# One row place fewer for the gathered expert rows, one place more for the streamed weights

## What was changed

The gather ring has 10 places in all where it had 11 (8 always there as before, 2 instead of 3 in `fl_more`). The ring of streamed pieces has 4 places where it had 3, in both rings of that kind (`early`, for the second tile, and `piece`, for all that follows). A place of either ring is 8 KB in each partition. Which place a gather or a piece takes, and which earlier one it waits for, follows from these numbers.

```diff
@@ class Flow
-    PLACES, KEPT, DIAGS = 11, 8, 5
+    PLACES, KEPT, DIAGS = 10, 8, 5
@@ class Pieces
-    PLACES = 3
+    PLACES = 4
```

## What the kernel has to compute

```python
def peer_rows(xr, w_query, sub_keys, expert_u, expert_v):
    n = xr.shape[0]
    q = (xr @ w_query).reshape(n, PEER_HEADS, 2, PEER_DHALF).astype(F32)
    s = jnp.einsum('nhcd,ckd->nhck', q, sub_keys.astype(F32))
    s1, i1 = lax.top_k(s[:, :, 0], PEER_TOPK)
    s2, i2 = lax.top_k(s[:, :, 1], PEER_TOPK)
...
    top_s, top_pos = lax.top_k(cand_s, PEER_TOPK)
    eidx = jnp.take_along_axis(cand_i, top_pos, axis=-1)
    gate = jax.nn.softmax(top_s, axis=-1)
    u = expert_u[eidx].astype(F32)
    h = jax.nn.gelu(jnp.einsum('nhkd,nd->nhk', u, xr.astype(F32)), approximate=False)
    out = jnp.einsum('nhk,nhkd->nd', gate * h, expert_v[eidx].astype(F32))
```

## The kernel as it stood

| | |
|---|---|
| median of 3 runs | 3012.05 us (3006.53 to 3013.24) |
| profiled execution, its own time | 3012.05 us |
| its span in the trace | 3010.3 us |
| PE / DVE / ACT / POOL busy | 71% / 59% / 23% / 35% |
| moved by DMA | 1025.97 MB, mean 341 GB/s |

### Profiler output for the unedited kernel

The page is one execution under the profiler, slowest core; times in us unless marked ns, Lnnn a source line. Parts: engine busy times, 40 slices in busy tenths (PEclk is TensorE's granted clock), DMA queues, the critical chain, the costliest instruction groups (busy, mean ns, idle before and its releaser), DMA issues. The chain is left out here.

```text
span 3010.3 us, 33166 instructions
## 1 busy us (share of the span) xinstructions
PE 2135.4 (71%) x11513; PEld 1121.1 (37%) x11513; DVE 1784.5 (59%) x4171; ACT 683.0 (23%) x1972; POOL 1065.3 (35%) x995
## 2 busy tenths in 40 slices
PE   7989896568776867685577676775858768545554
PEld 3447685325443533432225222242324425212222
DVE  3454438355885754774846947657745455955555
ACT  2222121112221212212511115221113222111111
POOL 1033222332553643333333333433332232344442
PEclk9999798679987978896789888788869979677887
DMA  4330430899989999999999999999999999889998
GB/s 157 104 140 1 163 127 1 305 387 388 408 314 376 395 402 419 388 392 416 371 399 419 416 416 403 379 419 419 391 417 414 419 400 419 308 349 420 420 420 330
DMA packets 152164, 1025.97 MB, mean 341 GB/s; under 512 B 17852, under 2 KB 19180, under 8 KB 34112
## 3 DMA queue, kind: packets, MB, share of 16 engines
q0 software_dynamic: 116416, 823.23, 67.4%
q1 hardware_dynamic: 35584, 200.62, 16.9%
HBM read 1003.34 MB, written 19.44 MB: 340 GB/s over the span
## 5 line engine op out<-in xcount | busy, mean ns | idle before, releaser
L1337 PE MATMUL fl_acc<-fl_pairs,fl_diag 128*64 128x512 f32 x2448 | 837.3, 739 | 404.2 <-ACT fl_diag L1310 382.0
L1364 POOL DMA_INDIRECT fl_pairs<-in_peer_uv,fl_row_at x612 | 701.9, 1147 | 1152.6 <-PE fl_acc L1337 1031.0
L1290 DVE CUSTOM_DVE_ANT_0 fl_pairs<-fl_pairs,fl_rows 128x1024 f32<-128x1024 f32 x612 | 743.0, 1235 | 360.6 <-DMA fl_pairs<-in_peer_uv,fl_row_at 359.6
L1337 PEld LDWEIGHTS fl_acc<-fl_pairs,fl_diag 128*64 128x64 f32 x2448 | 266.9, 161 | 784.1 <-issue 742.4
L1316 ACT ACTIVATE fl_acts<-fl_dots 128x2 f32<-128x2 f32 x384 | 78.1, 204 | 1202.5 <-DVE fl_dots L1290 1202.3
L1337 PE MATMUL fl_acc<-fl_more,fl_diag 128*64 128x512 f32 x624 | 259.3, 736 | 94.9 <-ACT fl_diag L1310 94.0
L1310 ACT ACTIVATE fl_diag<-constants_sb,fl_mix 128x64 f32<-128x64 f32 x768 | 224.4, 341 | 324.6 <-DVE fl_mix L1280 323.7
L1364 POOL DMA_INDIRECT fl_more<-in_peer_uv,fl_row_at x156 | 175.0, 1122 | 254.8 <-PE fl_acc L1337 226.8
L1290 DVE CUSTOM_DVE_ANT_0 fl_more<-fl_more,fl_rows 128x1024 f32<-128x1024 f32 x156 | 188.4, 1222 | 93.4 <-DMA fl_more<-in_peer_uv,fl_row_at 93.3
L1280 DVE TENSOR_TENSOR fl_mix<-fl_row_gate,fl_acts 128x2 f32<-128x2 f32 x384 | 73.7, 193 | 129.2 <-ACT fl_acts L1316 73.1
L1337 PEld LDWEIGHTS fl_acc<-fl_more,fl_diag 128*64 128x64 f32 x624 | 74.2, 160 | 195.9 <-issue 183.7
(11 more groups left out here) (571 smaller groups left out, 2875.2 us busy)
## 6 DMA issues: line engine op xcount, KB each, us to landing
pc_piece<-in_kvq_by_pair SPq DMA_DIRECT2D x36, 1024.0 KB, 9.4
pc_piece<-in_query_by_head SPq DMA_DIRECT2D x32, 1024.0 KB, 9.6
pc_piece<-in_past_k SPq DMA_DIRECT2D x16, 1024.0 KB, 10.9
pc_piece<-in_past_v SPq DMA_DIRECT2D x16, 1024.0 KB, 11.9
ro_w_ring<-in_rwkv_w_rkv SPq DMA_DIRECT2D x24, 512.0 KB, 4.6
pc_piece<-in_out_by_pair SPq DMA_DIRECT2D x12, 1024.0 KB, 9.0
fl_pairs<-in_peer_uv,fl_row_at POOLq DMA_INDIRECT x612, 15.9
ft_ring<-in_query_by_head SPq DMA_DIRECT2D x8, 1024.0 KB, 4.9
```

Source lines behind the costliest of these rows:

```text
L1290: dve.tensor_tensor_reduce(pair, pair, self.rows[:, u % 2, j, :], 1.0, 0.0, ALU.mult, ALU.add, self.dots[:, u % 2, q, j:j + 1]).then_inc(* ...
L1337: mm = pe.matmul(self.acc[j * FOLD:(j + 1) * FOLD, half, :], self.diag[:, self.summed % self.DIAGS, j, :], self.pair(g)[:, D + half * HALF ...
L1364: pool.indirect_dma_start(self.pair(g), None, self.io["peer_uv"], bass.IndirectOffsetOnAxis(ap=self.row_at[:, u % TILES, j, q:q + 1], axis ...
```

## Measured

Change in run time: +0.59%.

The changed kernel takes 3032.31 us as the median of 7 runs (3024.61 to 3039.56), the kernel before, with its later runs on the same chip, 3012.05 us (3006.53 to 3018.98). The ratio is 1.0059 with a 95% interval of 1.0044 to 1.0075, which is 18 us slower (13 to 23); it is taken over all executions, 16 of the changed kernel, and so is a little less than the quotient of the two medians. The profiled execution of the changed kernel took 3024.4 us with a span of 3022.6 us, 12.3 us over the span of before; it lies at the lower end of its runs, so its trace holds only part of the 18 us. Where experiments are given in us over the kernel before, this is the ratio times 3012 us.

A forecast was written before the change was run, and what follows sets the result against it. The prediction took the kernel as bound by its DMA queues from about 525 us. Its terms, -2.5 us (narrow stages), -7.5 us (waits for new indices) and +5 us (lost gather place), sum to -5 us: 3007 us, between 2990 and 3026 us.

The forecast's parts named there:

- Bound by the DMA queues at 420 GB/s from 525 us on: From about 525 us: full stretches move 420 GB/s, bytes stay the same, so time moves only through holes in DMA traffic.
- The order of work (`plan`) is nearly unaffected by 10 instead of 11 places: Wide stages: with 10 or 11 gather places five turns still fit ahead of the sums; no time of its own.
- The gather place costs "one gather in each of two stretches, 5 us": Choice stretches, above all 2560 to 2700 us without pieces: one place less costs at most one gather each, two taken, +5 us.
- "The extra piece gives 10 us": Narrow stages: one more piece ahead, -2.5 us; three waits for new indices beside piece streams: one piece each, -7.5 us.
- Waits for pieces give nothing of their own: Direct waits for pieces, 39.7 us for the cached keys, lie where queues are full, so shortening them gains nothing.
- The strongest way to the other side: Extra piece delays awaited gathers, shorter ring runs dry in five choice stretches, 2.5 us twice each: about 3030 us; slower 0.28.

## Review

### Why the prediction was wrong

The main cause, shown by runs: the gather place that was taken away makes the kernel slower, and most of the loss lies in the two stretches of prompt attention, head norm and out projection, one for each prompt tile. There it costs about 6 us for the first tile and about 5 us for the second. In the first stretch the four kernels with 10 places beside it took 147.9 to 149.0 us and the three with 11 took 141.3 to 142.3 us; in the second it was 163.4 to 166.0 us against 157.1 to 159.9 us. With 12 places the first took 136.5 us, but that kernel also had one piece place fewer and came to it 18 us late. In these stretches the DMA rate has dips, and they hold more missing transfer with 10 places. A kernel with 10 gather places and the 3 piece places of before took 1.0050 times as long as the kernel before (1.0035 to 1.0064); the full change took 1.0059 times (1.0044 to 1.0075). With 10 places only at the gathers of those two stretches the ratio was 1.0034 (1.0018 to 1.0049), and with 10 places at all others 1.0007 (0.9995 to 1.0019).

**How one place costs about 6 us in such a stretch (read from the traces).** The plan sets the sums of a turn some ticks behind its dots, and only a sum frees a place. Where TensorE has no sum to do for a while, the places fill, GpSimd stops, and the DMA queues drain. These are the gathers that GpSimd issued about the first gap, in the kernel before and then in the changed one:

```profile
1416.81 0.95 POOL L1364 DMA_INDIRECT fl_pairs<-in_peer_uv,fl_row_at  x1 [0.30 <-issue]
1436.34 0.95 POOL L1364 DMA_INDIRECT fl_more<-in_peer_uv,fl_row_at  x1 [18.58 <-PE fl_acc L1337]
```

```profile
1420.60 0.94 POOL L1364 DMA_INDIRECT fl_pairs<-in_peer_uv,fl_row_at  x1 [0.30 <-issue]
1438.62 1.70 POOL L1364 DMA_INDIRECT fl_pairs<-in_peer_uv,fl_row_at  x1 [17.07 <-PE fl_acc L1337]
```

In both, GpSimd waits for some 18 us, and what was issued before has to fill this time at 2.5 us a gather. As an estimate, one place fewer is one gather fewer, at most 2.5 us, and three such gaps in a stretch allow up to 7.5 us; 6.1 and 5.3 us were lost. The transfer time missing in 150 us about the first stretch grew from 12.5 to 17.9 us, nearly the same sum, and about the second from 10.7 to 14.6 us. That the gaps come from the lag between dots and sums is read from the traces; taking the lag itself away was not tried. In the first gap VectorE also waited 6.82 us for `lam_rows`, a load of the mixing weight that is requested beside the gathers, and TensorE stood at the end of that stage for 8.45 us; this wait lies inside the pause of the sums; whether it lengthens it was not tried.

A guess at one of the gaps was tried and was wrong: letting the sums go ahead of the norm matmuls in the head norm left the changed kernel at 1.0067 (1.0047 to 1.0088) and the kernel before at 0.9993 (0.998 to 1.0006). The dip near 1490 us rose from 194 to 339 GB/s, others deepened, and the mean from 1400 to 1550 us stayed (370 and 371 GB/s). By its trace TensorE is held at the boundary of the stages for 10.25 us, while VectorE takes the last dots.

A wider gap alone does not cost time. From 1240 to 1300 us, at the change of layer, the rate falls to nearly nothing in both kernels, while GpSimd waits 16.55 us for a sum (16.46 us after). The rate from 1240 to 1300 us, 40 slices of 1.5 us each, before and then after:

```profile
GB/s 421 415 404 426 437 421 415 431 401 423 396 431 407 431 437 421 415 415 415 175 44 5 71 224 410 431 426 437 437 421 415 410 426 355 377 289 360 109 93 235
```

```profile
GB/s 415 426 426 404 426 415 426 426 399 426 421 407 429 421 426 415 426 399 131 16 0 5 0 197 426 360 360 415 399 426 421 421 437 437 426 415 388 82 0 191
```

In these 60 us the missing transfer grew by 2.3 us (mean 353 and 337 GB/s), but hardly any time was lost: the gather at 1230 us came 0.2 us later than before, the one behind the gap 0.5 us (1272.45 against 1271.97) and the one at 1299 us 0.4 us. Why this gap is free and those of the prompt stretches are not, no run shows.

**Bound by the DMA queues at 420 GB/s from 525 us on: right in the main.** Of the 12.3 us by which the two traces differ, 11.4 lie in stretches where the rate had gaps, and both kernels moved 420 GB/s from 2700 to 2775 us, where no pieces are streamed. The Trainium skill, page "DMA: Bandwidth & Descriptors", section "Where 436 GB/s comes from", gives 435 GB/s as the ceiling of the 16 ports, and this trace comes within 4% of it; that section also says that reads from HBM are held to about 358 GB/s by the HBM side, which this trace does not bear out, so the measured 420 decides.

**The order of work (`plan`) is nearly unaffected by 10 instead of 11 places: right.** VectorE has taken 262 dots at the mixing weight, 286 at the first head norm and 422 at the second in both kernels. The lateness is one of waits, not of another order.

**The gather place costs "one gather in each of two stretches, 5 us": the step that failed.** The whole loss with 10 gather places and the old 3 piece places was 15 us (ratio 1.0050), so the term was three times too small, and its place was wrong. I looked for gaps where VectorE is busy with the choice of the next experts and took two; the loss lies where the sums of the prompt stages pause, with three gaps in the first such stretch alone. That one gap costs one gather, 2.5 us, is not measured gap by gap. Through the choices between 1570 and 1820 us the changed kernel went only from 8.0 to 9.2 us late. At the last choice it even won some of its lateness back: 15 us late at 2620 us, 12 us at the end. The profile before had it: 370 GB/s in the window from 1425 us, where DVE was busy 62 of 75 us, most of it beside the prompt attention, and TensorE used no piece before the out projection at 1504 us.

**"The extra piece gives 10 us": the other step that failed.** With the fourth piece place 1.0059 and without it 1.0050, both with 10 gather places: no gain, and the intervals overlap. I had credited it with 2.5 us in the narrow stages and 7.5 us in the waits for new indices. In the narrow stages nothing can be told: at 1126 us the changed kernel was 2.2 us ahead of before, while four runs whose narrow stages are those of before lay from 1.2 us ahead to 3.1 us behind, and the other run with the fourth place lay 0.8 us behind. In the waits for new indices there was nothing to fill. GpSimd does stand still there, but the queues do not: these are the 50 us from the moment at which it writes out the indices of the third, fourth and fifth set, in the kernel before, with 3 piece places.

```profile
1330.00:1380.00 50.00, 36.81 (x101) 13.31 (x99) 19.27 (x41) 7.39 (x24) 17.53 (x19) 0.84 1.01 415
1736.00:1786.00 50.00, 43.00 (x118) 15.75 (x116) 19.50 (x38) 6.38 (x23) 22.07 (x22) 0.93 1.01 414
2159.00:2209.00 50.00, 37.46 (x106) 13.69 (x108) 16.94 (x37) 7.57 (x23) 19.11 (x20) 0.88 1.01 414
```

At 414 and 415 GB/s against 420 some 2 us of transfer are missing in all three together, and the term counted on 7.5. The changed kernel moved 417, 415 and 415 GB/s there. The step took the time for which GpSimd waits for time in which the queues are empty.

**Waits for pieces give nothing of their own: right.** The wait for cached keys fell from 39.7 to 5.2 us, while the queues in that stretch stood at 414 and 419 GB/s in the window from 2250 us. The shorter wait gave nothing here, where the queues that all requests share were already full. The Trainium skill, page "DMA: Bandwidth & Descriptors", section "Issuing engines are not separate DMA queues", says that transfers started by the sync engine and by gpsimd run on the same 16 engines and interleave; the trace agrees, with 419 GB/s for gathers and pieces together and 420 for gathers alone.

**The strongest way to the other side** was that the extra piece in flight delays the gathers and the shorter ring then runs dry in each of the five choice stretches, twice 2.5 us in each, 3030 us. Its time was near the 3032 us measured by luck: the loss is there without the extra piece (ratio 1.0050), and it lies in the prompt stages and not in the choice.

What stays open: the two traces hold 12.3 us of the 18 us by the ratio, and 11.4 of them lie in the two stretches. In the run with 10 places at the gathers of those stretches only, the loss was 10 us, and 8 us of the full change lie outside what that run shows. Where the rest lies, and whether the fourth piece place costs a little in the sample attention, where the changed kernel went from 11 to 15 us late and the kernel with 10 and 3 places from 12 to 13, can't be told from one trace of each.

### What to carry to other kernels

When two prefetch rings share one saturated DMA queue and the memory is fixed, give the place to the ring that still has requests to make when the queues run dry: list the gaps in the DMA rate, and for each ask which ring is full and what frees its places. Another place for the other ring gains nothing where the queues are full without it, even if an engine is seen waiting there: an engine's wait is not yet a gap in the rate. Nor does every gap cost time, so price a lost place by a run that takes it away in one stretch only.

### What was not expected

The value of a piece place is steep at one side and flat at the other: the fourth changed nothing that can be told (1.0059 against 1.0050), while taking the third away, with a twelfth gather place in its stead, made the kernel 27 us slower (1.0091, 1.0071 to 1.0110), though the two prompt stretches took 12 us less. In that run TensorE's wait for cached keys rose from 17.1 to 46.0 us.
